# Norm means: squares folded on GpSimd, two chunks on TensorE instead of four, and the mean computed inside a stage's second slab

## The diff under test

For the first eight norms GpSimd adds chunk 1 onto the summed chunk 0, and chunk 7 onto chunk 6; for the ninth only the former. TensorE reads two chunks (three for the ninth). For the first eight norms the mean moves from behind the first slab of the stage to between the halves of its second slab.

```diff
--- before.py
+++ after.py
@@ -211,6 +211,8 @@
         s.lin_done = sem("lin_done")
         s.norm_sq = sem("norm_sq")
         s.norm_pre = sem("norm_pre")
+        s.norm_fold = sem("norm_fold")
+        s.norm_last = sem("norm_last")
         s.norm_sum = sem("norm_sum")
         s.norm_std = sem("norm_std")
         s.norm_rstd = sem("norm_rstd")
@@ -588,6 +590,16 @@
                     pool.wait_ge(s.norm_pre, 2 * n + 1)
                 pool.tensor_tensor(sq[:, 0:2, :], sq[:, 0:2, :], sq[:, 2 * j:2 * j + 2, :], ALU.add).then_inc(s.norm_pre, 1)
 
+            def fold_first(n):
+
+                pool.wait_ge(s.norm_pre, 2 * n + 2)
+                pool.tensor_tensor(sq[:, 0, :], sq[:, 0, :], sq[:, 1, :], ALU.add).then_inc(s.norm_fold, 1)
+
+            def fold_last(n):
+
+                pool.wait_ge(s.norm_sq, 4 * n + 4)
+                pool.tensor_tensor(sq[:, 6, :], sq[:, 6, :], sq[:, 7, :], ALU.add).then_inc(s.norm_last, 1)
+
             def residual(stage, n, l=None):
 
                 for k in range(COUNT[stage]):
@@ -598,6 +610,9 @@
                     if j == 2:
                         add_squares(n, 1)
                         add_squares(n, 2)
+                        fold_first(n)
+                if n < 8:
+                    fold_last(n)
 
             def opening(stage, layer, l=None):
 
@@ -646,6 +661,8 @@
             norm_lo(0, range(DC // 2))
             add_squares(0, 1)
             add_squares(0, 2)
+            fold_first(0)
+            fold_last(0)
             pool.wait_ge(s.w_lo[0], 1)
             split_lo(pool, Slab(s, 1), 0)
             opening("ev_cf", 0)
@@ -755,7 +772,7 @@
                 part = slice(k * P, (k + 1) * P)
                 return w_hi[slab.slot][:, half, part], w_lo[slab.slot][:, half, part]
 
-            def slab_products(slab, rhs, waits=(None, None)):
+            def slab_products(slab, rhs, waits=(None, None), between=None):
 
 
                 slab.wait_bank_free(pe)
@@ -779,6 +796,8 @@
                                 wait_chunk(k)
                             mm = passes(out, w[k], chunk, k == 0, k == last)
                     mm.then_inc(s.lin_done, 1)
+                    if half == 0 and between is not None:
+                        between()
 
             def slab_tokens(slab, layer):
 
@@ -826,12 +845,15 @@
 
             def norm_mean(n):
 
-                for k in (0, 1, 6, 7):
+                parts = (0, 6) if n < 8 else (0, 6, 7)
+                for k in parts:
                     if k == 0:
-                        pe.wait_ge(s.norm_pre, 2 * n + 2)
-                    if k == 6:
+                        pe.wait_ge(s.norm_fold, n + 1)
+                    elif n < 8:
+                        pe.wait_ge(s.norm_last, n + 1)
+                    else:
                         pe.wait_ge(s.norm_sq, 4 * n + 4)
-                    mm = nc.tensor.matmul(stat[:, 0:T], const("mean1024"), sq[:, k, :], start=(k == 0), stop=(k == DC - 1))
+                    mm = nc.tensor.matmul(stat[:, 0:T], const("mean1024"), sq[:, k, :], start=(k == 0), stop=(k == parts[-1]))
                 mm.then_inc(s.norm_sum, 1)
 
             def late_products(slab, rhs, early, wait_chunk):
@@ -880,9 +902,14 @@
                     wait_hi(c)
                     wait_lo(c)
                 late_products(slab, operand, DC - 2, wait_chunk)
-                if n == 0:
-                    pe.wait_ge(s.loaded, 16)
-                norm_mean(n)
+
+            def mean_between(n):
+
+                def between():
+                    if n == 0:
+                        pe.wait_ge(s.loaded, 16)
+                    norm_mean(n)
+                return between
 
             def scaled(layer):
                 def wait_hi(k):
@@ -904,7 +931,7 @@
 
                 def up(slab, k, j):
                     if k >= 1:
-                        slab_products(slab, h_op(layer))
+                        slab_products(slab, h_op(layer), between=mean_between(n) if k == 1 else None)
                     else:
                         gained_products(slab, h_op(layer), n)
                 slabs("upA" + sfx, up, l)
@@ -940,7 +967,7 @@
 
             warming(19)
             gained_products(slab_at("ev_cf", 0), raw_op(0), 0)
-            slab_products(slab_at("ev_cf", 1), raw_op(0))
+            slab_products(slab_at("ev_cf", 1), raw_op(0), between=mean_between(0))
             for n in (2, 3):
                 slab_products(slab_at("ev_cf", n), h_op(0), scaled(0) if n == 2 else no_waits)
             def cf_products(taps):
@@ -988,7 +1015,7 @@
 
 
             gained_products(slab_at("od_lru", 0), raw_op(1), 2)
-            slab_products(slab_at("od_lru", 1), raw_op(1))
+            slab_products(slab_at("od_lru", 1), raw_op(1), between=mean_between(2))
             for n in (2, 3):
                 slab_products(slab_at("od_lru", n), h_op(1), scaled(1) if n == 2 else no_waits)
 
@@ -1111,7 +1138,7 @@
                                               ki2[:, head % 2, 0:(t + 1) * P], start=True, stop=True)
                     mm.then_inc(s.ix_mm, 1)
 
-                slab_products(slab_at("qi", 0, l), raw)
+                slab_products(slab_at("qi", 0, l), raw, between=mean_between(4 + 2 * l))
                 slab_products(slab_at("qi", 1, l), operand, scaled(2 + l))
                 slab_products(slab_at("k", 0, l), operand)
                 pe.wait_ge(s.rope_in, l + 1)
```

## What the kernel has to compute

```python
def rms_norm(x, w):
    xf = x.astype(jnp.float32)
    y = xf * lax.rsqrt(jnp.mean(xf * xf, axis=-1, keepdims=True) + NORM_EPS)
    return (y * w.astype(jnp.float32)).astype(x.dtype)

def first_block(x, ...):                       # DEPTH = 2, SEQ = 256, D_MODEL = 1024
    for layer in range(DEPTH):
        h = rmsnorm(x, mix_norm_g[layer])
        x = x + (even_mixer(h, ...) if layer % 2 == 0 else odd_mixer(h, ...))
        h = rmsnorm(x, ffn_norm_g[layer])
        x = x + conv_glu_ffn(h, ...)
    return x

def second_block(x, ...):
    for l in range(DEPTH):
        h = rms_norm(x, norm_mix_w[l])
        x = x + hybrid_mixer(h, w_in[l], ...)
        h = rms_norm(x, norm_ffn_w[l])
        x = x + conv_glu_ffn_2(h, ffn_w_up[l], ...)
    return rms_norm(x, norm_final_w)
```

## Baseline

| what | value |
|---|---|
| time, median of 3 runs | 1754.4 us (1753.83 to 1759.41) |
| span of the profiled execution | 1752.2 us |
| mean granted TensorE clock | 0.995 |
| TensorE (PE, matmuls) busy | 1714.4 us, 98% |
| VectorE (DVE) busy | 1359.9 us, 78% |
| ScalarE (ACT) busy | 999.9 us, 57% |
| GpSimd (POOL) busy | 680.6 us, 39% |
| chain that ended last | PE 92%, DVE 4%, ACT 2%, issue 1% |
| norm means (L834) in that chain | 1% |

### One profiled run, no edit

One profiled execution on the slowest core, in us unless ns is written; L12 is line 12 of the kernel. 1 busy time (PEld: TensorE's weight loads), 2 busy tenths in 40 slices (PEclk: granted clock), 3 DMA queues, 4 the chain that ended last, 5 costly groups with the idle time before them and its releaser, 6 DMA issues.

```text
span 1752.2 us, 30797 instructions
## 1 busy us (share of the span) xinstructions
PE 1714.4 (98%) x12360; PEld 1600.3 (91%) x12360; DVE 1359.9 (78%) x2072; ACT 999.9 (57%) x1558; POOL 680.6 (39%) x417
## 2 busy tenths in 40 slices
PE   9989999988999999999999999999999999999997
PEld 8989999987999989999778999999999877899997
DVE  6858877566687869985797699787996599669795
ACT  6475545684654554576564566456477556366462
POOL 7631104961310166344474511038344366431113
PEclk9999999999999999999999999999999999999999
DMA  8435555541455554464345455555455235545552
GB/s 293 146 113 180 193 175 176 193 128 54 145 188 185 179 180 160 158 211 142 104 145 189 148 181 189 179 185 176 150 181 182 97 130 182 181 144 193 184 178 85
DMA packets 80926, 288.23 MB, mean 164 GB/s; under 512 B 9104, under 2 KB 9360, under 8 KB 80656
## 3 DMA queue, kind: packets, MB, share of 16 engines
q1 hardware_dynamic: 79776, 283.15, 49.0%
q10 hardware_dynamic: 1008, 3.11, 0.5%
HBM read 285.18 MB, written 1.05 MB: 163 GB/s over the span
## 4 chain that ended last, share of the span: by engine, by line
PE 92%; DVE 4%; ACT 2%; issue 1%; DMA 0%; POOL 0%; SPq 0%; DVEq 0%; ACTq 0%; POOLq 0%
PE lin L718 24%; PE lin L720 23%; PE lin L719 23%; PE lin L745 4%; PE logit L745 4%; PE logit L746 2%; PE lin L746 2%; PE stat L834 1%; PE stat L1237 1%; PE tr L1237 1%; ACT w_hi L1302 1%; PE logit L1200 1%; PE logit L1109 1%; PE logit L1131 1%; PE logit L1033 1%
## 5 line engine op out<-in xcount | busy, mean ns | idle before, releaser
L1302 ACT ACTIVATE w_hi<-w_raw 128x1024 fp32r<-128x1024 f32 (+1 forms) x546 | 537.8, 1033 | 352.0 <-PE lin L720 249.6
L514 POOL TENSOR_TENSOR w_lo<-w_raw,w_hi 128x1024 fp32r<-128x1024 f32 (+1 forms) x197 | 473.5, 2415 | 337.6 <-ACT w_hi L1302 234.2
L514 DVE TENSOR_TENSOR w_lo<-w_raw,w_hi 128x1024 fp32r<-128x1024 f32 (+1 forms) x349 | 482.5, 1387 | 33.2 <-ACT w_hi L1302 31.0
L718 PE MATMUL lin<-h_pair,w_hi 128*128 128x256 f32 x1424 | 407.4, 286 | 3.3 <-DVE h_pair L523 2.4
L718 PE MATMUL lin<-hid_pair,w_hi 128*128 128x256 f32 x1408 | 402.1, 286 | 2.2 <-DVE hid_pair L523 1.7
L719 PE MATMUL lin<-h_pair,w_hi 128*128 128x256 f32 x1424 | 402.8, 283 | 0.0
L720 PE MATMUL lin<-h_pair,w_lo 128*128 128x256 f32 x1424 | 402.8, 283 | 0.0
L719 PE MATMUL lin<-hid_pair,w_hi 128*128 128x256 f32 x1408 | 398.3, 283 | 0.0
L720 PE MATMUL lin<-hid_pair,w_lo 128*128 128x256 f32 x1408 | 398.3, 283 | 0.0
L718 PEld LDWEIGHTS lin<-h_pair,w_hi 128*128 128x128 f32 x1424 | 273.0, 192 | 6.0 <-issue 3.9
L719 PEld LDWEIGHTS lin<-h_pair,w_hi 128*128 128x128 f32 x1424 | 273.1, 192 | 1.1 <-issue 0.7
(11 more groups left out here) (368 smaller groups left out, 3038.1 us busy)
## 6 DMA issues: line engine op xcount, KB each, us to landing
w_raw<-in_upA SPq DMA_DIRECT2D x112, 512.0 KB, 3.9
w_raw<-in_upB SPq DMA_DIRECT2D x64, 512.0 KB, 4.2
w_raw<-in_xbc SPq DMA_DIRECT2D x48, 512.0 KB, 4.4
w_raw<-in_dnA SPq DMA_DIRECT2D x32, 512.0 KB, 3.6
w_raw<-in_dnB SPq DMA_DIRECT2D x32, 512.0 KB, 3.7
w_raw<-in_z SPq DMA_DIRECT2D x32, 512.0 KB, 4.4
w_raw<-in_gates SPq DMA_DIRECT2D x32, 512.0 KB, 4.1
w_raw<-in_ps SPq DMA_DIRECT2D x32, 512.0 KB, 3.9
```

What stands on the lines that cost most here:

```text
L514: eng.tensor_tensor(w_lo[slab.slot][:, half, part], w_raw[slab.slot][:, half, part], w_hi[slab.slot][:, half, part].bitcast(F32), ALU.subt ...
L718: nc.tensor.matmul(out, lhs[0], rhs[0], start=first, stop=False)
L1302: nc.scalar.activation(w_hi[slab.slot][:, half, part], w_raw[slab.slot][:, half, part], ACT.Copy)\
```

## Forecast, written ahead of the run

TensorE, busy 98% of the span, was taken to bound the kernel. Net losses of 5.2 (FFN stages), 3.6 (mixers) and 2.2 us (first stage) gave 11 us, 1754.4 to 1765; the forecast was 1764 us, 80% range 1752 to 1770.

## On the chip

Change in run time: +1.2%.

| | before | after |
|---|---|---|
| time, median (lowest to highest) | 1754.27 us (1753.83 to 1759.41) | 1774.93 us (1773.72 to 1780.64) |
| ratio, 95% interval | | 1.0123 [1.0105, 1.0140] |
| time of the profiled execution | | 1774.57 us |
| span of the profiled execution | 1752.2 us | 1772.7 us |
| mean granted TensorE clock | 0.995 | 0.994 |

The kernel became slower by 20.7 us, 1.2%.

The account below looks back on a forecast made before the run.

Parts of the forecast that it names:

- TensorE bounds the kernel, and a smaller mean gives it time: At the eight norms that start a stage, halving the mean's records frees 0.77 us of TensorE each, 6.2 us together.
- The third slabs of the FFN stages: Split for third slab late: 0.8 us net per first-block stage, 1.8 us per second-block stage, 5.2 us together.
- The third slabs of the mixers: Openings of three mixers: last rounded chunk ready at 664.2 instead of 662.04, 1.2 us lost each, 3.6 us together.
- The folds "fall beside TensorE's work": The folds on GpSimd run beside TensorE's work; no time was counted for them.
- The first stage: It already waits for the scaled chunks, so it takes the full delay of 2.2 us.
- The prediction's other way: Third slabs have spare time or later waits absorb delays: 6.2 us gained, 1748 us; chance of over 0.3% faster 0.12.

## Review

### Why the prediction had the direction right and the size wrong

The prediction was 1764 us, from a sum of 11 us; the kernel took 1774.93 us against 1754.27, 20.7 us more, outside the range of 1752 to 1770. The steps that failed: the folds were counted as free and cost 6.7 us, the first stage was put at 2.2 us and cost 5.1, and nothing was counted behind the third slabs, where 3.6 us were lost. In what follows a slab is a block of weights that TensorE works through in about 5.9 us, a split is the subtraction that makes a half slab's low part, `w_lo`, and a stage is a run of slabs that starts with a norm.

**The main cause.** Computing the mean half a slab later is what makes the kernel slow. With the move alone, and no fold, it took 1773.07 us; with the folds alone and the mean in its old place 1755.9 us (ratio 1.0007 [0.9993, 1.0021]). VectorE and ScalarE run in order, and behind the root and the reciprocal stand the weight split or the scaled chunks that the third slab needs. In an FFN stage this split started 4.83 us behind the end of the first slab before, and 6.85 us behind it after: 2.0 us later, where the prediction had 2.2.

**TensorE bounds the kernel, and a smaller mean gives it time: right.** Taking four of eight records away was put at 0.77 us a norm; by the starts of the matmuls it is 0.86 us, 6.1 us in seven stages.

**The third slabs of the FFN stages: right in the first block, too high in the second.** The sum had 0.8 us net in each of the two stages of the first block and 1.8 us in each of the two of the second, where VectorE is saturated (20.88 of 21.00 us). Measured are 1.66 us of lag less 0.86 us of gain, 0.8 us in all four. The two stages with a saturated VectorE lost only 0.4 us more, later in the stage.

**The third slabs of the mixers: right.** 1.2 us net each was the term; 2.03 - 0.86 = 1.2 us is the measurement.

**The folds "fall beside TensorE's work": this step failed, by 6.7 us.** It looked only at whether GpSimd had time. It has, but GpSimd's work and VectorE's subtractions slow each other. The fold of 0.79 us moves GpSimd's split back, the second fold follows, and VectorE's last pair of subtractions for the stage's first operand, beside these two, takes 2.06 us instead of 0.83. That pair is what the last products of the first slab wait for: 0.6 us in three of the FFN stages, 1.2 to 1.3 us in the fourth and in the mixers. With the folds held back until the pair was done, the pair took 0.83 us again and the kernel 1767.18 us, 7.7 us less than with the whole change. The kernel before had shown the price: an earlier pair of these subtractions ran beside GpSimd's additions of squares and took 2.94 us. The Trainium skill, "GPSIMD Engine Reference", section 8, Key points, says that GpSimd shares its SBUF interfaces with VectorE and contends with VectorE instructions that have two SBUF inputs. The trace agrees: the slowed subtractions have two such inputs, while VectorE's addition of a PSUM bank took 0.68 us beside the first fold as it did before.

**The first stage: under-sized.** The term was 2.2 us. Up to the end of its third slab the stage lost 5.1 us. TensorE was busy for 1.61 of 3.5 us, and the granted clock was then 0.51 (1.2 GHz) over 7 us, with 30 matmuls in them instead of 60. With the first mean alone put back the clock stayed at 1.00, the stage lost nothing, and the kernel took 1771.38 us, 3.5 us less. With the move alone the clock stayed at 1.00 as well, and the stage lost 2.7 us: that is the price of the delay by itself, near the term. The other 2.4 us came with the halved clock, and why it came is only in part shown. The stage had it in the two traces with both the folds and the late mean, and in none of the three in which the first mean stood in its old place; but with the move alone TensorE was idle much the same, busy for 1.67 of 3.5 us, and kept its clock. The Trainium skill, "TensorE: Matmul & The Clock Gate", section "What's actually happening", says that the gate passes only a part of the clock's pulses by how busy the engine has lately been; the rows show both levels.

Near 96 us the kernel gained 1.6 us on the kernel before, which had a halved clock of 6.8 us there against 3.4 us. That is no part of the first stage's loss come back: with the first mean alone put back, and nothing lost in the first stage, 1.8 us were gained at the same place.

**Delays after the third slab: missing from the sum, 3.6 us.** The prediction counted each delay once, at the third slab. The engines behind it stay late: in each of the two mixers of the second block TensorE loses 0.5 us some 40 us later and 0.8 us some 60 us later (there it waits 0.65 us for a split of GpSimd), and in each of its two FFN stages 0.4 us more. With the move alone the same losses stand at the same places. The prediction's other way, by which the delays would be taken up again and the kernel take 1748 us, did not come about: behind the third slabs the delays grew.

Together: 3.2 us in the third slabs of the four FFN stages, 3.5 us in those of three mixers, 5.1 us in the first stage, 6.7 us at the ends of the first slabs and 3.6 us later, less the 1.6 us near 96 us, 20.5 us, the distance of the two spans (1772.7 and 1752.2 us).

### What to carry to other kernels

A small result that other engines wait for in order can be worth more early than cheap: 0.86 us saved on the bounding engine was lost 2.4 times over in a mixer by producing the result half a slab later. Before work moves to an idle GpSimd, look at what VectorE does at that very moment, and put the work where VectorE isn't making what TensorE waits for next. And count a delay to the end of the stage, not only where it is first felt. None of the kernels tried here had a lower median than the kernel before.

### What the hardware showed beyond that

Two 128x256 fp32 subtractions of VectorE took 0.83 us where GpSimd's work hardly overlapped them, and 2.06 us beside a split and a fold of GpSimd; GpSimd's fold took 0.79 us beside VectorE's addition of a PSUM bank and 1.66 us where it ran beside VectorE's split. Both engines pay. And the same idleness on TensorE did not always cost the same. A stretch of 4.3 us in which it was busy for 2.22 was followed by a clock of 0.51 with the first mean put back (18 matmul records in the next 3.4 us), and by a clock of 1.00 with the whole change (29 records). In the first stage, busy for 1.61 of 3.5 us was followed by the half clock with the whole change, and busy for 1.67 of 3.5 us with the move alone was not. What decides between the two stays open: it was not tried by itself.
